# Loads of x that wait for the weight block they name, in a decoder layer on eight cores

## The diff under test

A dictionary `landed` keeps, for each weight block, a flag object of its own with the semaphore and the count at which that block has landed. The loads of x read that object in place of the flag of the ring slot in which the block lies. The amounts of data, the queues and the instructions' order in each queue stay.

```
-        ring = {"req": 0, "emitted": 0, "free": list(range(NW)), "slot": {}}
+        ring = {"req": 0, "emitted": 0, "free": list(range(NW)), "slot": {}, "landed": {}}
...
                 k.dma(POOL, tl_w[s], fn(s), reads=rds, writes=[r_w[s]])
                 ring["slot"][j] = s
+                ring["landed"][j] = Reg()
+                ring["landed"][j].w = r_w[s].w
                 ring["emitted"] += 1
...
             def load(tt, after):
-                rds = [] if k.dry else [r_w[ring["slot"][after]]]
+                rds = [] if k.dry else [ring["landed"][after]]
```

## What the kernel has to compute

```
mod = silu(c) @ w_ada + b_ada                  # six vectors of 1024: sh1, sc1, g1, sh2, sc2, g2
h = x * (1 + sc1) + sh1
q, k, v, pool_in, ga, gb = split(h @ w_in)     # w_in: 1024 x 5376
att = dilated windowed attention, 3 groups of 4 heads, mixed by softmax denominators
branch_a = att @ w_branch_att
branch_b = (trailing means of pool_in - pool_in, per-group linear, scale) @ w_branch_pool
x = layer_norm(alpha * x + g1 * ((sigmoid(ga) * branch_a + sigmoid(gb) * branch_b) @ w_out))
h2 = x * (1 + sc2) + sh2
x = layer_norm(alpha * x + g2 * ((silu(h2 @ w_gate) * (h2 @ w_up)) @ w_down))
```

## The kernel as it stood

| | us |
|---|---|
| timed runs (3), lowest to highest | 2041.25 to 2422.63 |
| their median | 2259.1 |
| profiled execution, time | 2041.43 |
| its span, slowest core | 2040.4 |
| its spans, all cores | 2037.0 to 2040.4 |
| TensorE matmul busy | 1936.9 (95%) |
| VectorE / ScalarE / GpSimd busy | 914.8 / 795.5 / 141.3 |

### One profiled run, no edit

The page is one execution under the profiler, slowest core; times in us unless marked ns, Lnnn a source line. Parts: engine busy times, 40 slices in busy tenths (PEclk is TensorE's granted clock), DMA queues, the critical chain, the costliest instruction groups (busy, mean ns, idle before and its releaser), DMA issues.

```text
span 2040.4 us, 32395 instructions; the slowest of 8 cores (2037.0 to 2040.4 us)
## 1 busy us (share of the span) xinstructions
PE 1936.9 (95%) x11208; PEld 1005.4 (49%) x11208; DVE 914.8 (45%) x1434; ACT 795.5 (39%) x1343; POOL 141.3 (7%) x268
## 2 busy tenths in 40 slices
PE   0999999999999999999999998999999999999995
PEld 0566654444446644444455666444444564444442
DVE  0446653552325535534265666345331553542326
ACT  0555632551016326410266654246101642551026
POOL 1110100000000000000000000000000000000000
PEclk9999999999999999999999999999999999999998
DMA  8965734434435635456451123343543473434432
GB/s 161 245 107 96 147 100 87 64 67 77 83 73 106 185 63 106 80 120 150 82 114 42 32 53 104 74 73 64 91 79 66 103 183 77 73 63 73 82 63 83
DMA packets 58958, 193.42 MB, mean 95 GB/s; under 512 B 6832, under 2 KB 6832, under 8 KB 57520
## 3 DMA queue, kind: packets, MB, share of 16 engines
q0 software_dynamic: 38016, 136.20, 38.4%
q1 hardware_dynamic: 20784, 55.14, 8.1%
HBM read 300.24 MB, written 18.87 MB: 156 GB/s over the span
## 4 chain that ended last, share of the span: by engine, by line
PE 90%; DVE 4%; DMA 2%; issue 2%; ACT 1%; DVEq 0%; POOL 0%; ACTq 0%; SPq 0%; POOLq 0%
PE ps L369 80%; PE ps L1040 4%; PE ps L821 3%; PE ps L636 1%; PE ps L591 1%; DVE T L848 1%; DVE T L854 1%; DMA wring<-w_v 1%; DMA wring<-w_ada 1%; DMA T<-xT 1%; DVE T L605 0%; PE ps L411 0%; DVE u_t L508 0%; DVE T L654 0%; DVE attT L678 0%
## 5 line engine op out<-in xcount | busy, mean ns | idle before, releaser
L369 PE MATMUL ps<-T,wring 128*128 128x512 bf16 x4864 | 1078.5, 379 | 4.2 <-ACT sg_t L1001 4.2
L369 PEld LDWEIGHTS ps<-T,wring 128*128 128x128 bf16 x4864 | 475.7, 98 | 578.9 <-issue 6.7
L369 PE MATMUL ps<-hT,wring 128*128 128x512 bf16 x1792 | 416.0, 383 | 22.4 <-ACT hT L464 20.3
L1001 ACT ACTIVATE sg_t<-ps 128x512 f32<-128x512 f32 x176 | 103.2, 596 | 553.2 <-PE ps L369 546.4
L1002 DVE TENSOR_TENSOR T<-ps,sg_t 128x512 bf16<-128x512 f32 x176 | 120.3, 691 | 420.7 <-PE ps L369 379.6
L955 DVE SCALAR_TENSOR_TENSOR T<-ps,GA,T 128x512 f32<-128x512 f32 x256 | 192.1, 750 | 208.5 <-PE ps L369 205.9
L369 PEld LDWEIGHTS ps<-hT,wring 128*128 128x128 bf16 x1792 | 170.9, 99 | 228.9 <-issue 38.5
L369 PE MATMUL ps<-wring,hT 128*128 128x256 bf16 x1856 | 216.1, 275 | 5.5 <-ACT u_t L503 3.4
L369 PEld LDWEIGHTS ps<-wring,hT 128*128 128x128 bf16 x1856 | 186.1, 107 | 26.4 <-issue 7.2
L610 ACT ACTIVATE T<-T 128x256 bf16<-128x256 f32 (+1 forms) x232 | 104.3, 479 | 70.6 <-DVE T L605 64.1
L605 DVE TENSOR_TENSOR T<-ps,bias_t 128x256 f32<-128x256 f32 (+1 forms) x232 | 107.2, 499 | 52.0 <-PE ps L591 38.7
(11 more groups left out here) (81 smaller groups left out, 1064.2 us busy)
## 6 DMA issues: line engine op xcount, KB each, us to landing
wring<-w_gate POOLq DMA_DIRECT2D x44, 512.0 KB, 6.1
wring<-w_up POOLq DMA_DIRECT2D x44, 512.0 KB, 6.6
T<-xT SPq DMA_DIRECT2D x32, 512.0 KB, 7.8
wring<-w_down POOLq DMA_DIRECT2D x32, 512.0 KB, 6.9
outT<-T SPq DMA_DIRECT2D x64, 256.0 KB, 3.9
T<-xT SPq DMA_DIRECT2D x14, 1024.0 KB, 10.4
wring<-w_ada POOLq DMA_DIRECT2D x24, 512.0 KB, 8.9
wring<-w_pi POOLq DMA_DIRECT2D x16, 512.0 KB, 5.7
```

The costliest lines, as they stand in the source:

```text
L369: fns = [lambda lhsT=lhsT, rhs=rhs, i=i: nc.tensor.matmul(psum[bank][:, cols[0]:cols[1]], lhsT, rhs, start=(i == 0), stop=(i == n - 1)) fo ...
L1001: k.op(ACT, lambda: nc.scalar.activation(sg_t[:, si, :], psum[bg][:, :], AF.Silu), reads=[ps_reg[bg]], writes=[r_sg[si]])
```

## Forecast, written ahead of the run

It took TensorE to bind the kernel after its start (matmuls busy 95%) and the DMA engines before. The first matmul coming 4.5 to 8 us earlier, taken as 6, gave 2041 - 6 = 2035 us, range 2028 to 2042.

## On the chip

New time over old: 0.9977, so close to no change.

| | before | after |
|---|---|---|
| profiled execution, us | 2041.43 | 2037.52 |
| its span, slowest core, us | 2040.4 | 2036.5 |
| its spans, mean of the eight cores, us | 2038.1 | 2034.6 |
| first projection matmul, mean of the cores, us | 51.16 | 47.73 |
| span less that start, mean of the cores, us | 1986.90 | 1986.85 |

The ratio of the times, after to before, is 0.9977 (95% interval 0.9968 to 0.9986): 0.23% faster, 4.7 us of some 2042.

The account below looks back on a forecast made before the run.

Parts of the forecast that it names:

- of the 18 us of earlier issue not all is gained, since the bytes remain: First x load: can be issued 18 us earlier, but the DMA engines are already full from 20 to 38 us.
- weights and first load together end near 44.5 us, and modulation adds 3.3 us: Kernel start: blocks 4 to 9 and first x load end at 44.5 us in whichever order; modulation then takes 3.3 us.
- The last x load, forecast at 65 us instead of 69: Last x load lands at about 65 us instead of 69, releasing the blocked weight stream 4 us earlier.
- a load with a fair half of the engines would take part of w_v's transfer out of its way: Before the first matmul, which doesn't need w_v: with a fair half for x, part of w_v's transfer vanishes from the wait.
- The range of 4.5 to 8 us for the start: First projection matmul comes at 44.5 to 48 us, 4.5 to 8 us earlier.
- the lower end: Smallest forecast gain at the first projection matmul: 4.5 us earlier, at 48 us.
- The earlier end of the sum: Largest forecast gain at the first projection matmul: 8 us earlier, at 44.5 us.
- x could hold up the last weights and make the kernel slower: x delays w_ada blocks 5 to 7 and w_qk: first matmul at 54.4 us, 2 us later, hence 2043 us.
- The forecast of 2035 us: Whole kernel: 2041 us less 6 us gives 2035 us; within 2% given 0.96.

## Afterwards

### Why the prediction was nearly right, and where it was off

**The cause.** The change gained 0.23% (interval 0.14 to 0.32%), because the DMA engines no longer pause between the last weights and the first load of x. Before, no packet started from about 37.25 to 40.5 us on the slowest core; in the mean of the cores the engines stood idle for 3.82 us between 34 us and the last packet of that load, after the change for 0.08 us. The first projection matmul comes at 47.73 us instead of 51.16 in the mean of the cores. What follows that matmul takes 1986.9 us in both kernels, so the 3.43 us pass to the end undiminished. With the first load put back behind w_v (weight block 9) and nothing else changed, the pause came back, the first matmul at 51.46 us and the time with it (2041.85 us in the profiled execution).

**That of the 18 us of earlier issue not all is gained, since the bytes remain: right.** With the load issued 12 us later than the change does, behind the last w_ada block (7), the first matmul came at 47.63 us and nothing was lost; issued 3.0 us earlier than before, behind the first w_qk (block 8), it came at 48.31 us and had most of the gain. Between the issue that closes the pause and that of the change, an earlier issue only makes the transfer last longer: 25.05 us instead of 14.03 on the chains of the two kernels.

**That weights and first load together end near 44.5 us, and modulation adds 3.3 us: right for the order that occurred.** The load landed at 44.2 us on the slowest core and the first matmul came 3.3 us behind it, at 47.54 us. Over the cores it came at 47.04 to 48.80 us. The last load of x, forecast at 65 us instead of 69, landed by 64.2.

**That a load with a fair half of the engines would take part of w_v's transfer out of its way: the step that failed.** The range of 4.5 to 8 us for the start was 4.5 us without this, for the pause, and the rest for it; the sum took 6 us, so 1.5 us hung on it. On the slowest cores the first matmul came 4.9 us earlier (47.54 us against 52.44), so this term brought at most 0.4 us, and the gain of the whole kernel is 4.7 us, the lower end. While both queues were at work, from 23 to 36 us, the load of x had 27% of the DMA engines' time and the weights 75%, as nearly as many packets of the one queue as of the other went through and one of weights takes three times as long as one of x. So w_v kept its place ahead of x: its last packet ended at 41.1 us, that of x at 42.7. The Trainium skill says in "DMA: Bandwidth & Descriptors", section "Queues, rings and completion order", that each DMA engine goes round its queues packet by packet. The trace agrees in the counts: 882 packets of weights and 868 of x within 25 us when both had work all the time, with no wait on the first load.

That the time fell even by the lower end is in part luck: it goes by the slowest core, and the slowest cores had the longest pauses; in the mean of the cores the first matmul gained only 3.43 us, less than the lower end.

**The earlier end of the sum existed, but it would have paid little.** With no wait at all on the first load w_v was out of the way, and the first matmul came at 41.37 us. The second load of x then came late, TensorE stood for about 3 us ahead of its projection, and the mean span fell by 1.7 us only. The kernel's time was 2037.1 us, as with the change as it was made; on one core the clock fell to its lower level in that wait, and the projection took 6.56 us instead of 3.61. A sum that stops at the first matmul needs the next wait behind it as well.

**That x could hold up the last weights and make the kernel slower: it did so by less than x gained.** The last w_ada block was used at 33.24 us instead of 31.59, still 11 us ahead of x.

**The base.** The forecast of 2035 us was counted from the profiled 2041 us, and not from the median of the three timed runs in the table, 2259.1 us. Set beside that median it reads as a drop of 10%, which no row bears out; the claim was 6 us, 0.3%, and 4.7 us were measured.

### What to carry to other kernels

When a wait on a transfer names a ring slot, look up which block is the slot's newest by the time the wait is emitted; it can be one that is issued six blocks later. What the wrong wait costs isn't the time by which the transfer was held back, but the time in which the DMA engines had nothing to do: look for empty slices in their busy row, and don't count a lead over engines that are full, unless it puts the load ahead of bytes that its first reader doesn't need (first matmul at 41.37 us instead of 47.73). How two queues share the engines can be estimated from packets: nearly equal counts, each weighted by how long one packet holds an engine. Then follow the next load as well, since bytes brought forward push others back.

### What the runs showed of the hardware

**When the loads of x start into empty engines, one core of each neighbouring pair is late.** Before the change the slow core of each pair (0 and 1, 2 and 3, 4 and 5, 6 and 7) had its first matmul at 52.2 to 52.8 us and the fast one at 49.3 to 50.8; the fast one was the one with the smaller time of issue, by 0.10 to 0.64 us, in all four pairs, and again in all four with the first load put back behind w_v. The busy tenths of the DMA engines before, 34 to 52 us in slices of 0.45 us, core 7, which issued at 37.36 us:

```profile
core 7 of [0, 1, 2, 3, 4, 5, 6, 7], span 2037.0 us
DMA  9774100002938999999999679997999899979899
GB/s 173 146 146 82 18 0 0 0 0 55 64 86 341 419 419 396 410 410 410 373 287 314 182 250 310 223 209 187 355 314 328 309 373 305 387 218 369 300 364 337
```

and core 6, which issued at 38.00 us:

```profile
core 6 of [0, 1, 2, 3, 4, 5, 6, 7], span 2040.4 us
DMA  9999211000000046999959679989998999799879
GB/s 191 164 191 228 46 36 18 0 0 0 0 0 0 0 41 168 373 273 378 232 146 214 196 259 287 319 237 291 300 350 296 337 305 273 250 391 314 273 250 323
```

By the packets in the trace, the first one of core 7 comes 1.0 us after its issue, that of core 6 2.5 us after. The slow core's first load then also moves more slowly: the packets of x until its end took 117 to 124 ns each in the four pairs, those of the fast one 101 to 109. After the change there is no such start, and the even cores, late in every pair before, gained 4.8 us at the first matmul (52.48 to 47.64 in the mean) and the odd ones 2.0 (49.85 to 47.83). So the slowest core, which sets the time, gained more (4.7 us) than the mean span (3.3 us, from 2038.03 to 2034.77). Whether the neighbours hold each other up was not tried, and the times of issue don't show which was first on the chip, since each core's are counted from its own start.

**The pause itself.** Core 7 had no packet under way for 2.0 us, between its last weights and its first packet of x: 0.9 us from the last weight packet to the issue of the load, and 1.0 us from there to the first packet. The Trainium skill puts the fixed part of one transfer at about 2.0 us, most of it behind the last byte ("DMA: Bandwidth & Descriptors", section "Anatomy of one DMA — SWDGE (gpsimd) path"). The pause of core 7 agrees with that in size, but only half of it lies behind the last byte; the 3.0 us of core 6 don't follow from it.
